# The shared expert's up projection moved from the end of the expert loop to the routing stage and behind the third expert

### Which function is being tuned?

```python
def swiglu(x, w1, w3, w2):
    return (jax.nn.silu(x @ w1) * (x @ w3)) @ w2

def moe_ffn(xs, router_w, router_bias, exp_w1, exp_w3, exp_w2, sh_w1, sh_w3, sh_w2):
    scores = jax.nn.sigmoid((xs @ router_w).astype(jnp.float32))
    ...   # group-limited top 6 of 64, weights w, slots grouped by expert
    xg = xs_pad[slot_tok].reshape(n_blocks, EXPERT_BLOCK, D)
    yg = lax.map(expert_block, (xg, blk_e)).reshape(P, D) * slot_w[:, None]
    routed = jax.ops.segment_sum(yg, slot_tok, num_segments=T + 1)[:T]
    return routed + swiglu(xs, sh_w1, sh_w3, sh_w2)
```

### What does the change do?

The shared up weights (2 MB) are loaded before the expert stage, into the part of `work` that `acc` takes later, in place of a load into ring slot 3 near the end of the expert loop. To clear that place, the token rows are staged in the gather and result buffers (`xg`, `yb`). The first two up blocks run in the routing stage: one as the normed chunks come out, one between the small count products. The other two run together behind the third expert (unit 2). The shared activations get a buffer of their own, and the scratch region of the descriptor generator shrinks from the default to 8192 bytes per partition.

```diff
--- before.py
+++ after.py
@@ -184,10 +184,12 @@
         tok_lo = both[:, 0:NK * E // 2].bitcast(bf16).rearrange("p (n e) -> p n e", n=NK)
         tok_hi = both[:, NK * E // 2:NK * E].bitcast(bf16).rearrange("p (n e) -> p n e", n=NK)
         at_pos = hT[:, DC * T + DC * E:DC * KEYS].bitcast(bf16).rearrange("p (n s) -> p n s", n=NK)
-        prod_a = work[:, TT * D:TT * D + NK * E].rearrange("p (k t e) -> p k t e", k=K, t=TT)
-        prod_b = hT[:, DC * T + DC * E:DC * KEYS].rearrange("p (k t e) -> p k t e", k=K, t=TT)
+        prod_a = prod_b = hT[:, DC * T + DC * E:DC * KEYS].rearrange("p (k t e) -> p k t e", k=K, t=TT)
         scoreT = yb[0][:, 0:T // 2]
         comb = xg + [both[:, 0:D], both[:, D:2 * D]] + yb
+        staged = xg + yb
+        sh_up = work[:, 0:UP]
+        sh_w13 = sh_up.rearrange("p (a c f) -> p a c f", a=2, c=DC)
         o2 = [0]
 
         def few(n):
@@ -200,7 +202,8 @@
         gtop = take(TT * G * 8)
         cmpa = take(TT * G * G)
         select_to_cmpa = work[:, at_select:o[0]]
-        shared = [work[:, at_select - TT * E + n * T:at_select - TT * E + (n + 1) * T] for n in range(2)]
+        shared_sb = sb("shared_sb", [128, 2 * T])
+        shared = [shared_sb[:, n * T:(n + 1) * T] for n in range(2)]
         assert o[0] <= 12800
         gsum = few(TT * G)
         cmpb = few(TT * G * G)
@@ -333,6 +336,7 @@
 
         SHARED, EXTRA = 3, 2
         CHUNK_BANK = (3, 0, 1, 2, 4, 5, 6, 7)
+        SHARED_BANK = (6, 5, 0, 3)
 
         def slot_of(u):
             return (3, 2, 0, 1)[u % RING]
@@ -428,6 +432,9 @@
                 sp.dma_start(rw_sb.rearrange("p c e -> p (c e)"), router_w[i]).then_inc(rw_in, 16)
                 sp.dma_start(bias_sb[:, :], router_bias[i].partition_broadcast(128)).then_inc(rw_in, 16)
 
+            def load_shared(i):
+                sp.dma_start(sh_up, sh_w[i][:, 0:UP]).then_inc(sh_in, 16)
+
             def load_moe(i):
                 m = M[i]
 
@@ -465,8 +472,6 @@
                 for u in range(E - 4, E - 1):
                     refill_up(u + 1, slot_of(u + 1))
                     refill_down(u, slot_of(u))
-                sp.wait_ge(m["up_ps"], E - 3)
-                sp.dma_start(slot_ap(SHARED)[:, 0:UP], sh_w[i][:, 0:UP]).then_inc(sh_in, 16)
                 refill_down(E - 1, slot_of(E - 1))
                 sp.wait_ge(m["dn_ps"], E - 3)
                 sp.dma_start(slot_ap(SHARED)[:, UP:SLOT], sh_w[i][:, UP:SLOT]).then_inc(sh_in, 16)
@@ -496,10 +501,13 @@
                 load_unit(u)
             sp.wait_ge(pj_ps, 6 * NPAIR)
             sp.dma_start(ring[:, 0:DC * D], wo).then_inc(mixer_out_in, 16)
-            for u in range(WO_UNITS, LATE):
+            for u in range(WO_UNITS, LATE - 2):
                 load_unit(u)
             sp.wait_ge(o_ps, NPAIR)
             load_router(0)
+            load_shared(0)
+            for u in range(LATE - 2, LATE):
+                load_unit(u)
             sp.wait_ge(modt_used, LATE)
             load_moe(0)
 
@@ -519,8 +527,11 @@
             sp.dma_start(cs_row, c_row.partition_broadcast(128)).then_inc(crow_in, 16)
             load_router(1)
             sp.wait_ge(glu_ps, DC)
-            for u in range(LATE, UNITS):
+            for u in range(LATE, UNITS - 1):
                 load_unit(u)
+            sp.wait_ge(nrm_out, 8 * J_LN + DC)
+            load_shared(1)
+            load_unit(UNITS - 1)
             sp.wait_ge(pw2_ps, DC)
             sp.wait_ge(modt_used, UNITS)
             load_moe(1)
@@ -558,10 +569,8 @@
                 pool.wait_ge(posk_rdy, i + 1)
                 for n in range(2):
                     nc.gpsimd.memset(act[n], 0.0).then_inc(cleared, 1)
-                for n in range(2):
-                    nc.gpsimd.memset(xg[n], 0.0).then_inc(cleared, 1)
                 pool.wait_ge(hd_out, 64 * (i + 1))
-                pool.wait_ge(cleared, 4 * (i + 1) + 2)
+                pool.wait_ge(cleared, 2 * (i + 1) + 2)
                 pool.wait_ge(big_rdy, i + 1)
                 pool.wait_ge(idx_rdy, i + 1)
 
@@ -717,9 +726,9 @@
 
                 def row_out(t):
                     a.wait_ge(hrow_ps, t + 1 + i * TT)
-                    A(acc[:, t, :], bank(1 if t % 2 == 0 else 4, 2), ACT.Copy).then_inc(hrow_sb, 1)
+                    A(staged[t], bank(1 if t % 2 == 0 else 4, 2), ACT.Copy).then_inc(hrow_sb, 1)
                     a.wait_ge(hrow_sb, t + 1 + i * TT)
-                    a.dma_start(h_rows[i][t * 128:(t + 1) * 128, :], acc[:, t, :]).then_inc(hd_out, 16)
+                    a.dma_start(h_rows[i][t * 128:(t + 1) * 128, :], staged[t]).then_inc(hd_out, 16)
 
                 for t in range(TT):
                     row_out(t)
@@ -748,12 +757,19 @@
                         a.dma_start(rows[:, ds(u, 1), half * 512:(half + 1) * 512].rearrange("p e d -> p (e d)"), src)\
                          .then_inc(y_out[par], 16)
 
+                def shared_silu(blk):
+                    a.wait_ge(sh_ps, 2 * blk + 1 + 5 * i)
+                    A(shared[blk], bank(SHARED_BANK[2 * blk]), ACT.Silu).then_inc(sh_gate, 1)
+
+                shared_silu(0)
                 a.wait_ge(big_rdy, i + 1)
                 either(0, lambda big: silu(0, 0, 0, big))
                 either(1, lambda big: silu(1, 0, 1, big))
+                a.wait_ge(hd_out, 64 * (i + 1))
                 either(0, lambda big: store(0, 0, 0, big))
                 either(2, lambda big: silu(2, 1, 0, big))
                 either(1, lambda big: store(1, 0, 1, big))
+                shared_silu(1)
                 with nc.scalar.Fori(0, (E - 4) // 4) as g:
                     for r in range(4):
                         either(g * 4 + (3 + r), lambda big: silu(g * 4 + (3 + r), 1, (1 + r) % 2, big))
@@ -763,11 +779,6 @@
                 either(E - 1, lambda big: store(E - 1, 32 * ((E - 1) // 2), 1, big))
                 a.sem_inc(m["t_yev"], 1)
 
-                def shared_silu(blk):
-                    a.wait_ge(sh_ps, 2 * blk + 1 + 5 * i)
-                    A(shared[blk], bank(0), ACT.Silu).then_inc(sh_gate, 1)
-
-                shared_silu(0)
                 a.wait_ge(unit_rdy, i + 1)
                 many = nc.scalar.value_load(unit_i[0:1, XMAX:XMAX + 1], min_val=0, max_val=XMAX)
                 with nc.scalar.If(many > 0):
@@ -782,7 +793,7 @@
                                     .rearrange("p u d -> p (u d)"), yb[0]).then_inc(m["t_yout"], 16)
                         a.wait_ge(m["t_yout"], j * 16 + 16)
                         A(tick[0:1, i:i + 1], zero[0:1, 0:1], ACT.Copy)
-                shared_silu(1)
+                a.sem_inc(sh_gate, 1)
 
             nc.scalar.preload_act_table(ACT.Sqrt)
             a.wait_ge(x_in, 32)
@@ -1229,11 +1240,23 @@
                         last = tr(bank(1 if t % 2 == 0 else 4, 2)[:, c * 128:(c + 1) * 128], hM[:, c, t * 128:(t + 1) * 128], ident)
                     last.then_inc(hrow_ps, 1)
 
+                def shared_up(blk, a, chunks, wait=None):
+                    for c in chunks:
+                        if wait:
+                            wait(c)
+                        last = mm(bank(SHARED_BANK[2 * blk + a]), sh_w13[:, a, c, blk * 128:blk * 128 + 128], hM[:, c, :],
+                                  start=(c == SHARED_ORDER[blk, a][0]), stop=(c == SHARED_ORDER[blk, a][-1]))
+                        if c == SHARED_ORDER[blk, a][-1]:
+                            last.then_inc(sh_ps, 1)
+
+                SHARED_ORDER = {(b, a): APPLY_ORDER if (b, a) == (0, 0) else range(DC) for b in range(2) for a in range(2)}
+
                 pe.wait_ge(scoreT_rdy, i + 1)
                 for j in range(2):
                     last = tr(bank(3)[:, 0:TT * E].rearrange("p (q j e) -> p j q e", q=2, j=2)[:, j], scoreT[:, j * 128:(j + 1) * 128], ident)
                 last.then_inc(score_ps, 1)
-                pe.wait_ge(nrm_out, 8 * (J_FFN0, J_FFN1)[i] + DC)
+                pe.wait_ge(sh_in, 16 + 32 * i)
+                shared_up(0, 0, APPLY_ORDER, lambda c: pe.wait_ge(nrm_out, 8 * (J_FFN0, J_FFN1)[i] + APPLY_ORDER.index(c) + 1))
                 for t in range(2):
                     rows_of(t)
                 for kk in range(K):
@@ -1259,16 +1282,22 @@
                 last.then_inc(idx_ps, 1)
                 pe.wait_ge(count_rdy, 1 + 3 * i)
                 mm(bank(0)[0:E, 0:1], total, ident[:, 0:1], start=True, stop=True).then_inc(count_ps, 1)
+                pe.wait_ge(hrow_sb, TT + i * TT)
+                shared_up(0, 1, range(0, 1))
                 pe.wait_ge(count_rdy, 2 + 3 * i)
                 mm(bank(0)[0:E, 8:9], upto_b[:, :], extra_b[:, 0:1], start=True, stop=True)
                 mm(bank(3)[:, 320:320 + E], extra_b[:, :], upper_b[0:E, 0:E], start=True, stop=True).then_inc(count_ps, 1)
+                shared_up(0, 1, range(1, 2))
                 pe.wait_ge(count_rdy, 3 + 3 * i)
                 mm(bank(0)[0:1, 16:16 + XMAX], ones_b[0:E, 0:1], passed_b[:, :], start=True, stop=True)
```

(41 more changed lines are left out.)

### Where does the old version spend its time?

One profiled execution on the slowest core, in us unless ns is written; L12 is line 12 of the kernel. 1 busy time (PEld: TensorE's weight loads), 2 busy tenths in 40 slices (PEclk: granted clock), 3 DMA queues, 4 the chain that ended last, 5 costly groups with the idle time before them and its releaser, 6 DMA issues.

```text
span 2119.4 us, 30756 instructions
## 1 busy us (share of the span) xinstructions
PE 1847.9 (87%) x9520; PEld 983.2 (46%) x9521; DVE 864.2 (41%) x1525; ACT 458.9 (22%) x823; POOL 389.3 (18%) x577
## 2 busy tenths in 40 slices
PE   5999999886998889887999998877888899988996
PEld 3455555434544444444444443344444444544543
DVE  1556767566322222222116499575222212222226
ACT  4144444221111011111011554330111111111112
POOL 0010000011111111111105388012111111111113
PEclk9999999997999999999999999898999999999998
DMA  9488011357999999999988102257999999999955
GB/s 402 182 335 339 1 40 48 151 218 269 397 410 402 398 394 393 404 399 394 373 357 307 76 1 119 86 243 280 391 405 403 399 395 406 390 406 392 395 185 209
DMA packets 95681, 625.11 MB, mean 295 GB/s; under 512 B 16128, under 2 KB 16256, under 8 KB 57472
## 3 DMA queue, kind: packets, MB, share of 16 engines
q1 hardware_dynamic: 44640, 499.70, 58.7%
q0 software_dynamic: 26112, 79.72, 10.4%
q10 hardware_dynamic: 24864, 44.84, 5.8%
HBM read 563.38 MB, written 76.28 MB: 302 GB/s over the span
## 4 chain that ended last, share of the span: by engine, by line
PE 56%; DMA 26%; DVE 8%; POOL 5%; issue 3%; ACT 2%; SPq 0%; POOLq 0%; ACTq 0%; DVEq 0%
DMA ring<-in 23%; PE PS L1171 10%; PE PS L1165 9%; PE PS L1178 5%; PE PS L1192 4%; PE PS L1203 4%; PE PS L1392 3%; POOL work L649 3%; PE PS L1129 3%; PE PS L1082 3%; PE PS L1053 2%; PE PS L1120 2%; PE PS L1015 2%; PE PS L1092 2%; POOL work L617 2%
## 5 line engine op out<-in xcount | busy, mean ns | idle before, releaser
L1171 PE MATMUL PS<-ring,work 128*64 128x256 f32 x3360 | 420.1, 406 | 112.9 <-DMA ring<-in 91.9
L1171 PEld LDWEIGHTS PS<-ring,work 128*64 128x64 f32 x3360 | 260.7, 146 | 248.4 <-DMA ring<-in 97.8
L1581 DVE TENSOR_TENSOR work<-work,PS 64x256 f32<-64x256 f32 x105 | 44.4, 423 | 524.9 <-ACT work L716 523.0
L1178 PE MATMUL PS<-ring,work 128*64 128x512 f32 x840 | 203.3, 605 | 1.3 <-DVE work L1593 1.2
L1165 PE MATMUL PS<-ring,work 128*128 128x512 f32 x400 | 184.1, 615 | 22.4 <-DMA ring<-in 16.1
L569 POOL COPY col_i<-idx 128x1 int32 (+1 forms) x128 | 23.4, 182 | 799.9 <-PE PS L1203 792.4
L1587 DVE COPY work<-PS 128x1024 f32<-128x1024 f32 x128 | 156.8, 1225 | 16.7 <-PE PS L1203 12.8
L575 POOL DMA_INDIRECT work<-h_rows,col_i x128 | 125.1, 978 | 166.0 <-issue 166.0
L1203 PE MATMUL PS<-cst,work 128*128 128x128 f32 x1040 | 142.4, 281 | 14.0 <-DMA work<-h_rows,col_i 14.0
L716 ACT ACTIVATE work<-PS 64x256 f32<-64x256 f32 x105 | 39.5, 376 | 517.9 <-PE PS L1171 515.6
L1203 PEld LDWEIGHTS PS<-cst,work 128*128 128x128 f32 x1040 | 115.0, 142 | 67.1 <-issue 52.4
(11 more groups left out here) (264 smaller groups left out, 2200.7 us busy)
## 6 DMA issues: line engine op xcount, KB each, us to landing
ring<-in SPq DMA_DIRECT2D x156, 2048.0 KB, 8.6
ring<-in SPq DMA_DIRECT2D x132, 1024.0 KB, 10.8
y_rows<-sq POOLq DMA_DIRECT2D x2, 14336.0 KB, 59.5
y_rows<-work ACTq DMA_DIRECT2D x210, 128.0 KB
ring<-in SPq DMA_DIRECT2D x3, 4096.0 KB, 15.4
y_rows<-work ACTq DMA_DIRECT2D x46, 256.0 KB
ring<-in SPq DMA_DIRECT2D x2, 3072.0 KB, 17.2
work<-in SPq DMA_DIRECT2D x2, 2048.0 KB, 17.0
```

The costliest lines, as they stand in the source:

```text
L1171: last = mm(bank(6)[64 * q:64 * q + 64, 0:F], lhs(c)[:, 0:64], w13(s)[:, q, c, :], start=(c == 0), stop=(c == DC - 1), tile_position=(0, 6 ...
L1178: last = mm(bank(4)[64 * q:64 * q + 64, :], actT[par][:, kk, 0:64], w2(s)[:, kk, q * 512:(q + 1) * 512], start=(kk == 0), stop=(kk == 1), ...
```

### What were the times without the change?

| | before |
|---|---|
| median of three runs | 2116.54 us |
| the profiled execution's own time | 2121.22 us |
| its span | 2119.4 us |
| mean granted clock of TensorE | 0.95 |
| TensorE busy | 1847.9 us (87%) |
| VectorE busy | 864.2 us (41%) |
| ScalarE busy | 458.9 us (22%) |
| GpSimd busy | 389.3 us (18%) |
| share of the chain that ended last: TensorE / DMA / VectorE / GpSimd | 56% / 26% / 8% / 5% |
| of that chain, loads into the weight ring | 23% |

### What was expected?

Both expert loops were taken as bound by the weight stream. Layer 0 summed to +9 -2 +1 -3 -6 = -1 us, layer 1 to +12 -2 +1 -3 -10 = -2: 3 us less, 2114 us, range 2100 to 2126.

### Did it help?

The edit cost 0.7% of the run time.

The changed kernel takes 2135.17 us (median of five runs, 2133.55 to 2137.74) against 2119.61 us before in the same comparison (2116.13 to 2124.58). The ratio is 1.007, with a 95% interval of 1.0055 to 1.0086: slower by 0.7%, or about 15 us.

What follows compares the result with a forecast made beforehand.

Steps and rivals of the forecast that it cites:

- The stream runs dry behind the third expert: Behind unit 2, the shared pair holds back units 3 onward by 14 us; idle stream costs about 9 and 12 us.
- Some 2 us of slack in each loop: In each layer's expert loop, some 2 us of the time lost to the idle stream is given back.
- The shared up load, taken out of the queue ahead of the last expert's down weights: Near each expert loop's end: loading the shared up weights during the mixer takes 5.2 us out of the stream per layer.
- The 7.07 us block between the last down product and the extra unit: At each expert loop's end: removing this shared block gains only 1 us in layer 0, about 5 us in layer 1.
- Shared work in routing keeps the clock up: Routing stage: first expert's 5.68 us comes nearer 3.67 us; with its row transposes about 3 us gained per layer.
- The blocks in the routing stage: First two shared blocks, 14 us, fill TensorE's idle time in routing; they may delay the row transposes by 1 us.
- The other three shared blocks at the end: Tail blocks under the row gathers that GpSimd issues: removing them gives nothing or 1 to 2 us.
- The strongest counter-case of the prediction: Behind unit 2: the refill queue absorbs the shared pair, only the gains are left, and the time is about 2096 us.

### Why was the prediction wrong?

The main cause of the measured outcome: two shared up blocks, 13.7 us of TensorE work in a row, stand behind the third expert of each layer, where too little is queued for the DMA engines to cover them. TensorE frees no weight slot in that time, so no refill is issued from 538.04 to 555.61 us, and the weight stream falls from 407 GB/s to 51 GB/s for ten microseconds in layer 0 (24 GB/s in layer 1). The loop is bound by that stream for most of its length (TensorE was busy 92 of the 100 us from 600 us before the change, the DMA engines for all of them), and the loss stays to its end: the changed kernel ran 10.0 us late at the ninth expert of layer 0 and 10.8 us late at the 63rd. With the same pair added to the kernel before and nothing else changed, the kernel took 2145.75 us against 2119.49 us, about 25 us more. With the pair moved four experts later in the changed kernel, the time was that of the kernel before (ratio 1.0003, against 1.007). From the third expert to the 63rd the lateness grew by 24.2 us in both layers together with the pair behind the third expert, by 12.0 us with it behind the seventh, and by 13.1 us with it behind the 35th. The difference of 11 to 12 us is most of the loss.

The prediction was 2114 us in a range of 2100 to 2126 us; 2135.17 us was measured. It had the mechanism of the loss, but priced it too low, and it set against it gains of which about half are not there. For the pair it put 9 + 12 us, less 4 us of slack, so 17 us; added alone, the pair cost about 25 us. For the rest of the change it put 20 us of gains; 25 us less the 15 us of the whole change leaves about 10 us for them (4 to 16 us by the two intervals), if the parts add up. Point by point, a unit's lateness being the shift of its activation copy against the kernel before, and unit 2 the third expert:

- **The stream runs dry behind the third expert.** Forecast as 9 us in layer 0 and 12 us in layer 1, from an idle stream of 8 to 10 us and of about 12 us. Right in kind, and nearly in size: from unit 2 to unit 62 the changed kernel's lateness grows by 10.5 us and by 13.7 us. By the DMA engines' shares around the pair the stream idled for 10.3 us in layer 0 and 9.8 us in layer 1.
- **Some 2 us of slack in each loop give part of it back.** Not seen. The lateness was +10.0 us at unit 8 and +10.8 us at unit 62 in layer 0, +14.6 and +17.5 us in layer 1. Two kernels with the same loop differ by up to 3 us in this, so 2 us could hide in it, but no sign of them shows.
- **The shared up load, taken out of the queue ahead of the last expert's down weights, saves 5.2 us of stream in each layer.** This is the largest step that failed. That TensorE waited once for those weights, a chain piece of 16.29 us, was taken for proof that the stream binds there. The piece runs from the issue of a load to its landing, and TensorE was busy for most of it: 14.60 us of the 15 us from 1995 us and 9.62 us of the next 10 us, in the kernel before. Over the last experts TensorE is the bound (20.00 of 20 us busy at 1040 to 1060 us before the change). With the load put back into the changed kernel the time was 2136.57 us, a ratio of 1.0075 against 1.007: about 1 us in place of 10 (by the two intervals from 5 us less to 7 us more). Taking the load out of the kernel before was not tried. The windows on which this rests (length, busy time of TensorE, its weight loads, VectorE, ScalarE and GpSimd with instruction counts, granted clock, DMA share, GB/s):

```profile
1995.00:2010.00 15.00, 14.60 (x75) 8.06 (x74) 3.71 (x5) 1.36 (x3) 1.79 (x6) 1.00 1.01 385
2010.00:2020.00 10.00, 9.62 (x63) 4.99 (x63) 2.50 (x4) 2.00 (x3) 1.08 (x2) 1.00 0.76 264
```

- **The 7.07 us block between the last down product and the extra unit: 1 us in layer 0 and 5 us in layer 1.** Probably too high. Moving that block alone behind the extra unit, in the kernel before, gave a ratio of 0.9987 (0.9973 to 1.0002), about 3 us less and at most 6 us. In the changed kernel's layer 1 the extra unit then waited 3.04 us for its own weights, and its up product took 8.77 us and not 7.14 us. The granted clock was 0.87 in that stretch (2050 to 2060 us), a mix of the levels 1.2 and 2.4 GHz. The page "TensorE: Matmul & The Clock Gate" of the Trainium skill (Part 1: The HAM clock gate) says that the default state is the throttled one and that activity releases the throttle; the slower product behind a wait agrees. The price of such a wait varies: in the kernel with the pair behind the 35th expert the same product took 7.13 us behind a wait of 2.63 us, in the one with the load put back 10.19 us behind a wait of 3.13 us. In layer 1 of the changed kernel the lateness falls from 17.5 us at unit 62 to 14.0 us at the end of the extra unit, so the 7.1 us of work removed there paid 3.5 us, about half.
- **Shared work in routing keeps the clock up, 3 us for each layer's first expert.** Failed in size. The first row transposes took 1.11 us where they took 1.98 us, the first up product 5.36 us where it took 5.68 us, so 1.2 us came of it in layer 0 and not 3 us. The granted clock was 1.00 from 503 to 509 us and 0.72 in the 6 us behind: in those first 6 us TensorE was busy for only 1.92 us, waiting for the gather and for its next instructions. And the store of the token rows, on the chain just ahead, took 8.24 us and not 6.71 us. Layer 0's first unit came 0.4 us later in sum, layer 1's expert stage did not gain on its start either (+4.2 us at the router's products, +4.0 us at the first unit).
- **The blocks in the routing stage cost 1 us at most.** Right: the first lies where TensorE waited for the norm, the second under the store and gather of the rows, and the first expert's up product starts 0.7 us later.
- **The other three shared blocks at the end, under the row gathers, are worth nothing or 1 to 2 us.** Right within what a trace tells: behind layer 0's extra unit, which ends 6.3 us late, the next stage's products start 5.3 us late.

Where the lateness of the changed kernel arises, in one profiled execution: +10.5 and +13.7 us in the loops, nothing at the first experts, and 10.6 us back at the two ends (from +10.8 to +4.2 us between unit 62 and layer 1's routing, from +17.5 to +13.5 us between layer 1's unit 62 and the end). That makes 13.6 us; the spans differ by 13.5 us, as they must, and the medians by 15.6 us. The two gains tried alone, the load and the block, come to about 4 us. What makes up the rest of the 10.6 us was not settled.

The strongest counter-case of the prediction, that the refill queue absorbs the pair behind the third expert and leaves 2096 us, did not come true. Nor did full absorption at the seventh or the 35th expert: with the pair there the DMA engines still idled for 4.7 and for 8.6 us in layer 0, and neither place made the kernel faster than before.

That the smaller scratch region of the descriptor generator costs nothing was not tried by itself. The pair added without it cost all that had to be explained.

### What carries over to other kernels?

In a loop that is bound by its weight stream, extra compute holds back slot releases and with them the refills. The stretch from one release to the next was 17.6 to 17.7 us at each of the three places tried; what was queued left the stream idle for 10.3 us of it behind the third expert, 4.7 us behind the seventh and 8.6 us behind the 35th. So look at the queue at the place itself, and try more than one place: the idle time of the stream did not give the price by itself, as the 35th was no dearer than the seventh. Before taking a load out of a stream-bound loop, look at the last iterations by themselves: a landing that ended a wait is no proof that bytes bind there, if TensorE was busy through most of that piece of the chain. And work removed ahead of a wait for a load pays only until that load's landing becomes the wait.

### What did the runs show of the hardware?

- The DMA engines moved about 400 GB/s for the whole loop, 404 GB/s from 600 to 700 us and 428 GB/s from 608 to 618 us in the kernel before, weights, gathers and stores together. The page "DMA: Bandwidth & Descriptors" of the Trainium skill (Bandwidth) puts the fabric's ceiling at 435 GB/s and a core's part at about 358 GB/s when both cores of a memory domain stream. This kernel runs on one core, and its 404 GB/s agrees: it lies under the ceiling and over the part of a core that shares its memory.
- Fourteen microseconds more of dense work in the routing stage kept TensorE's clock up for the first row transposes, but only in part for the first expert behind them: the granted clock was 1.00 from 503 to 509 us, where it was 0.50 from 502 to 508 us before, and 0.72 in the next six microseconds, where it was 0.60.
- Between two kernels with the same loop, one profile each, the time from unit 2 to unit 62 differed by -2.6 and +0.7 us, so shifts smaller than 3 us need repeated timings.
